# Identity products without a reader removed from TensorE's queue in every stage of a two-block network

### What does this kernel compute?

```python
def second_block(x, c, positions, ...):
    ...
    for i in range(DEPTH_2):              # 4 layers: mLSTM, window attention, HGRN2, differential attention
        mod = jnp.einsum('bd,sde->sbe', cond, ada_w[i]) + ada_b[i][:, None, :]
        shift, scale, gate = jnp.split(mod, 3, axis=-1)
        h = x * (1 + scale[0][:, None]) + shift[0][:, None]
        y = mixer_i(h, ...)
        x = layer_norm(DEEPNORM_ALPHA * x + (1 + gate[0][:, None]) * y, ln_g[i, 0], ln_b[i, 0])
        h = x * (1 + scale[1][:, None]) + shift[1][:, None]
        y = swiglu(h, ffn_w_in[i], ffn_w_out[i])
        x = layer_norm(DEEPNORM_ALPHA * x + (1 + gate[1][:, None]) * y, ln_g[i, 1], ln_b[i, 1])
    return x

def reference(x, ...):
    x = first_block(x, ...)               # x + hybrid_mixer(rms_norm(x)), then x + hier_moe(rms_norm(x))
    return second_block(x, ...)
```

### What does the change do?

The helper and all its calls are taken out, 156 products in all: 3 at the end of the first projection, 40 at the end of the gated delta rule, 5 in each of five turns of the sparse attention, 7 at the start of the mixing stage, 2, 6 and 6 in the routing, 15 at the start of the second block, 16 at the end of the HGRN2 mixer, and 9 in each of the four layer tails. The call of the woven attention had a count of 0. All waits, products and transposes that somebody reads keep their order.

```diff
-def stir(k, pe, bank, count):
-
-    for _ in range(count):
-        pe.matmul(k.ps[:, bank, 0:P], k.ident[:], k.ident[:], start=True, stop=True)
...
@@ project
-            if stirs:
-                for j in range(2):
-                    pe.wait_ge(drained[j], turn[j][-1])
-                stir(k, pe, 4 * (1 - turn[0][-1] % 2), stirs)
...
@@ first hidden features of the second block
-            stir(k, pe, 0, 15)
             open_features(k, pe, lambda kt: (hs, splits_for(kt)))
...
@@ layer tail
             def turn_norm(site, t):
                 for i in range(8):
-                    if i == 0 and not site and t == (not early):
-                        stir(k, pe, 0, 9)
                     if i % 4 == 0:
                         pe.wait_ge(normed, 4 * site + 2 * t + i // 4 + 1)
...
@@ routing
-            stir(k, pe, 5, 2)
...
-            stir(k, pe, 5, 6)
             pe.wait_ge(q["picked"], 1)
...
-            stir(k, pe, 5, 6)
             pe.wait_ge(q["high"], NT)
...
@@ end of the gated delta rule
             for t in range(NT):
                 pe.wait_ge(gb.g.drained[t], len(gb.g.chunks))
-            stir(k, pe, 0, 40)
...
@@ sparse attention, turn
             if i in (2, 12, 13, 14, 15):
                 pe.wait_ge(q["biased"], i + 1)
-                stir(k, pe, 4 + i % 3, 5)
             pe.wait_ge(q["raised"], i + 1)
...
@@ mixing
-            stir(k, pe, 0, 7)
             for _ in tail.pe(pe):
                 pass
...
@@ end of the HGRN2 mixer
-                stir(k, pe, 0, 16)
                 for i in range(8):
                     if i % 4 == 0:
                         pe.wait_ge(q["gated"], i // 4 + 1)
```

More of the change, by code:

```diff
@@ L486, in feed_forward_pieces, with project @@
     return pieces
-def project(k, name, finish, feature_major=False, also=(), beside=None, between=None, stirs=0, opening=None, taken=None,
+def project(k, name, finish, feature_major=False, also=(), beside=None, between=None, opening=None, taken=None,
             later=0, aside=False):
@@ L3380, in conv_and_adds @@
                     return {**short_conv(k, B, st), **adds(0, 1, 3, 4, 5, 6, 8, 9, 10, 11)}
-                project(k, "sc_in", features_to(k, B.u), True, stirs=3, between=fetches(0, (5, 6, 7, 8, *range(10, 19))),
+                project(k, "sc_in", features_to(k, B.u), True, between=fetches(0, (5, 6, 7, 8, *range(10, 19))),
                         beside=lambda st, drained, landed: adds(*range(1, 10)), later=1,
@@ L3785, in pe_turns @@
                 pe.wait_ge(self.placed, len(self.preps))
-                stir(self.k, pe, 2, self.stirs)
             if self.lam is None:
```

### What does the profiler show before the change?

The page is one execution under the profiler, slowest core; times in us unless marked ns, Lnnn a source line. Parts: engine busy times, 40 slices in busy tenths (PEclk is TensorE's granted clock), DMA queues, the critical chain, the costliest instruction groups (busy, mean ns, idle before and its releaser), DMA issues. The chain is left out here.

```text
span 2204.4 us, 31046 instructions
## 1 busy us (share of the span) xinstructions
PE 2072.6 (94%) x12551; PEld 1567.8 (71%) x12551; DVE 1375.2 (62%) x1947; ACT 824.3 (37%) x1070; POOL 145.7 (7%) x246
## 2 busy tenths in 40 slices
PE   7999989999999988999999899999989999999997
PEld 7888767644433333887887878888877887887886
DVE  6996687411211111667887768876877887767445
ACT  4453244311111110444343653344644333554442
POOL 2100100000000000001111001110000110000000
PEclk9999999999999999999999999999999999999999
DMA  8945654799999999546996449985446995536651
GB/s 293 311 136 167 186 178 129 311 421 420 420 421 420 421 420 409 191 146 211 381 351 222 135 135 364 350 297 164 139 150 189 369 347 183 176 106 200 191 186 62
DMA packets 282177, 567.87 MB, mean 258 GB/s; under 512 B 62112, under 2 KB 175136, under 8 KB 257456
## 3 DMA queue, kind: packets, MB, share of 16 engines
q1 hardware_dynamic: 260752, 490.21, 62.5%
q0 software_dynamic: 21280, 75.63, 9.3%
HBM read 564.71 MB, written 1.05 MB: 257 GB/s over the span
## 5 line engine op out<-in xcount | busy, mean ns | idle before, releaser
L324 PE MATMUL ps<-st_hi,sb_h_hi 128*128 128x512 f32 (+1 forms) x728 | 272.4, 374 | 11.3 <-DVE sb_h_lo L1211 4.6
L326 PE MATMUL ps<-st_hi,sb_h_lo 128*128 128x512 f32 (+1 forms) x728 | 264.9, 364 | 0.0
L325 PE MATMUL ps<-st_lo,sb_h_hi 128*128 128x512 f32 (+1 forms) x728 | 264.7, 364 | 0.0
L1891 PE MATMUL ps<-es_raw,moe_hg 128*64 128x512 f32 x904 | 223.9, 601 | 12.6 <-DMA es_raw<-in_w_expert_gate_dram 9.5
L324 PE MATMUL ps<-ring_hi,sb_h_hi 128*128 128x512 f32 (+1 forms) x504 | 192.8, 382 | 7.2 <-DVE hg_QF L4096 3.6
L326 PE MATMUL ps<-ring_hi,sb_h_lo 128*128 128x512 f32 (+1 forms) x504 | 189.1, 375 | 0.0
L325 PE MATMUL ps<-ring_lo,sb_h_hi 128*128 128x512 f32 (+1 forms) x504 | 189.0, 375 | 0.0
L296 DVE TENSOR_TENSOR st_lo<-ring_raw,st_hi 128x2048 fp32r<-128x2048 f32 (+1 forms) x66 | 148.9, 2256 | 42.7 <-ACT st_hi L286 42.7
L296 DVE TENSOR_TENSOR st_lo<-st_raw,st_hi 128x2048 fp32r<-128x2048 f32 x64 | 146.3, 2288 | 30.3 <-ACT st_hi L286 30.3
L324 PEld LDWEIGHTS ps<-st_hi,sb_h_hi 128*128 128x128 f32 x728 | 138.9, 191 | 36.9 <-issue 9.9
L1891 PEld LDWEIGHTS ps<-es_raw,moe_hg 128*64 128x64 f32 x904 | 69.9, 138 | 125.0 <-issue 123.2
(11 more groups left out here) (771 smaller groups left out, 4139.3 us busy)
## 6 DMA issues: line engine op xcount, KB each, us to landing
t_aw<-in_ada_w_dram POOLq DMA_DIRECT2D x144, 512.0 KB, 6.3
es_raw<-in_w_expert_up_dram SPq DMA_DIRECT2D x58, 1024.0 KB, 26.4
es_raw<-in_w_expert_gate_dram SPq DMA_DIRECT2D x55, 1024.0 KB, 26.2
es_raw<-in_w_expert_down_dram SPq DMA_DIRECT2D x55, 1024.0 KB, 26.4
st_raw<-in_ffn_w_in_dram SPq DMA_DIRECT2D x90, 512.0 KB, 5.6
ring_raw<-in_ffn_w_in_dram SPq DMA_DIRECT2D x86, 512.0 KB, 6.1
ring_raw<-in_ffn_w_out_dram SPq DMA_DIRECT2D x23, 1024.0 KB, 7.0
st_raw<-in_ffn_w_out_dram SPq DMA_DIRECT2D x21, 1024.0 KB, 7.4
```

The source lines that it names most:

```text
L324: pe.matmul(out, a_hi, b_hi, start=start, stop=False, skip_group_check=True)
L325: pe.matmul(out, a_hi, b_lo, start=False, stop=False, skip_group_check=True)
L326: return pe.matmul(out, a_lo, b_hi, start=False, stop=stop, skip_group_check=True)
L1891: last = pe.matmul(ps[h * SL:(h + 1) * SL, bank, :], M.hg[p // 2 % 2][:, kt, at:at + SL], w[h][:, kt - a, :], start=kt == 0, stop=kt == 7, ...
```

### How fast was the old version?

| | before |
|---|---|
| time, median of 3 runs | 2215.81 us (2208.98 to 2216.48) |
| time of the profiled execution | 2206.2 us |
| its span | 2204.4 us |
| TensorE (PE) busy | 2072.6 us, 94% |
| VectorE (DVE) busy | 1375.2 us, 62% |
| ScalarE (ACT) busy | 824.3 us, 37% |
| DMA, mean over the span | 258 GB/s |
| mean granted TensorE clock | 0.986 of full speed |
| records of `stir` (L344) on PE | 312, median 275 ns each, from 51.5 to 2001.6 us |
| idle time of PE just before them | 8.4 us |

### Did it help?

The edit hardly moved the run time (+0.24%).

Without the identity products the kernel took 2218.05 us (median of 12 runs, 2213.34 to 2221.56) against 2212.98 us of the kernel before (12 runs, 2206.39 to 2216.48): ratio 1.0024, 95% interval 1.0013 to 1.0035. It is slower by 5.3 us by the ratio (0.0024 x 2213), somewhere between 2.9 and 7.7 us. The profiled executions are 2204.4 us (before) and 2213.9 us (after) long. They lie 9.5 us apart, more than the medians do, because the profiled execution of before (2206.2 us) was quicker than the median of its kernel by 6.8 us.

What follows compares the result with a forecast made beforehand. The prediction took TensorE to bound the kernel. Clock falls of 8.5 to 12 us, less 6 us of queueing that comes back, gave +2.5 to +6 us, so 2220 us, between 2209 and 2231 us.

Steps and rivals of the forecast that it cites:

- The first step: End of the gated delta rule: 40 products fill 9.10 us; removal brings the meeting hardly nearer, leaves TensorE idle over 9 us.
- Queueing in three layer tails: Tails of the second, third and fourth layers: transposes queue behind nine products taking 2.25 us; 1.3 us back for each.
- The sparse attention and the mixing stage: Both places together give 2 us of queueing back, as VectorE is mostly busy there anyway.
- Falls of the clock: After emptied gaps TensorE's clock falls to 0.50; five to seven falls at 1.7 us cost 8.5 to 12 us.
- the five named places: Falls expected at gated delta rule, second block's start, first layer's tail, HGRN2 mixer's end and both routing waits.
- The rival: Clock holds through gaps shorter than 4 us, only the long one costs 1.7 us, 6 us come back: about 2211.5 us.

### Why was the prediction right, and what was off in it?

**The outcome.** The forecast was 2220 us, a change of +2.5 to +6 us, from 8.5 to 12 us of lost clock less 6 us of queueing that comes back. Measured were 2218.05 us and +5.3 us (ratio 1.0024, interval 1.0013 to 1.0035). The main cause is TensorE's clock: without the identity products the mean granted clock of the runs fell from 0.982 to 0.972, and products behind the emptied waits ran at little more than half pace (the first twelve behind the gated delta rule took 4.89 us and not 2.87). Taking out only the 129 products that stand outside the tails of layers 2 to 4 made the kernel 8.4 us slower (interval 5.3 to 11.3), with a clock of 0.973. Taking out only the other 27, in those tails, made it 6.4 us faster (4.0 to 8.8), with a clock of 0.983, about as before. The whole change is the sum of these opposite effects.

**The first step, that most of the products' time is slack.** It held. Taking the 40 products out of the end of the gated delta rule brought the engines' meeting behind them no nearer (to 0.01 us), and TensorE idled 9.36 us in their place, where over 9 us were forecast.

**Queueing in three layer tails, forecast 1.3 us each.** The forecast was that transposes queued behind nine identity products in each tail and would start earlier without them. The mechanism was right and the size too small: the three gained 1.70, 2.01 and 1.87 us, 5.6 us where 3.9 us were forecast. The error was the earliest start of the first transpose, put at 1303.2 us, which is 1.0 us behind the start of VectorE's writing of their operand (1302.17 us). It starts 0.69 us behind it (2.54 us before the change), as soon as the first of four parts is written. ScalarE reads what the first transposes leave and starts 1.7 us earlier, too.

**The sparse attention and the mixing stage, forecast 2 us back.** This step failed in sign. The stretch grew by 2.72 us in the kernel after, and by 3.33 us in both kernels that took only products in short gaps out. The forecast counted products that stood ahead of ready work and left out the clock. What their absence gave back in the sparse attention was 0.3 us at the first of five groups of products and nothing at the next three, where VectorE's instructions kept their distances to 0.01 us until the clock fell. With them gone TensorE waited 0.25, 1.03 and 2.22 us between small products, the clock fell to 0.50 for 13 us, and the transposes, the sparse attention's last products and the mixing's first ones ran at half pace (eight records of transposes took 1.94 us for 1.06, a product's record 0.63 us for 0.40).

**Falls of the clock, forecast five to seven at 1.7 us.** The mechanism was right, that a fall of the clock follows an emptied wait; one price for all was wrong. Behind the gated delta rule the first twelve products lost 2.0 us. The start of the second block lost 1.4 us, the routing 0.7 us, the first layer's tail 0.6 us, the end of HGRN2 0.3 us: 5.0 us for the five named places, where 8.5 to 12 us were forecast. The routing's share is uncertain, as that stretch grew by 1.84 us in a kernel that kept the products there and lost those of the sparse attention, the mixing and the first projection. A fall costs its lost work only where the work at the low clock is what sets the end; in the last three places waits for VectorE or the weights follow the slow products, which is a reading of the traces and was not tested by itself. The averages say the same. Over the runs the clock lost 24 us more of full speed than before (0.0283 x 2216 us against 0.0177 x 2211 us), while its price in time was 8.4 us by the kernel without the 129 products, and 10.9 us if the 5.6 us of the tails are added to the 5.3 us of the whole change.

**How far the sum was luck.** In part it was. Against the forecast the tails gave 1.7 us more, the mixing stage and the sparse attention cost 4.7 us more (+2.7 for -2), and the five named places cost 3.5 to 7 us less. These errors largely cancel, so a total inside the forecast does not bear out each of its terms.

**The rival: the clock holds through gaps under 4 us, so only the long one costs, and the kernel gets faster, to about 2211.5 us.** It did not come to that. Waits of 1 to 2.2 us in a row brought the clock down in the sparse attention, and that was the dearest place of all. But a gap below 4 us does not always end in a fall. At the start of the second block a gap of 3.55 us did in two kernels, and in a third, with the same gap, the clock stood at 1.00 over the next 4 us and the stretch lost nothing. The Trainium skill, "TensorE: Matmul & The Clock Gate", Part 1 on the clock gate, puts it that "the default state is throttled, and activity releases the throttle". By that rule, the trace agrees: at the gated delta rule the grant was 0.50 from inside the 9.36 us gap until some 4.5 us of products had run.

**What stays open.** The touched places add up to +2.1 us in the two traces, and the runs say +5.3 us (2.9 to 7.7). Some falls of the clock come in stretches that nothing changed, at other places in other executions. In 32 runs of the kernel before, the mean clock went from 0.979 to 0.985 and the time from 2207.4 to 2220.2 us, and the two are correlated at -0.83. One trace of each kernel can't tell whether the change adds to these falls, or whether the difference is chance. Nor was it shown why a kernel with only the 49 products of the short gaps removed had a wait of 4.00 us between the last expert and the second block; a packet of the DMA queue named "instruction" fell inside it. That such a wait can come from removing instructions elsewhere means that a part of any difference here may be of this kind, and no run excludes it.

### What carries over to other kernels?

Products that nobody reads have two effects, and each site has to be judged by itself: as activity in a wait they keep TensorE's clock up, and as entries of the queue they hold up whatever gets ready behind them. Keep those whose last one is issued before the awaited data arrives, and take out those that still run when it does and whose gap is short (1.7 us here): taking out 27 of 156 gave 6.4 us, taking out all cost 5.3 us. Price a fall of the clock by the work that stands on the path right behind it, and look at rows of short waits as well as at the one long gap.

### What did the runs show of the hardware?

- A TensorE that is busy by its records can lose its clock. With 144 one-column products in the queue in place of 40 identity products it was busy for 8.00 of 8 us at a clock of 1.00, and then, still busy in every window, at 0.50. The Trainium skill, "TensorE: Matmul & The Clock Gate", section "HAM oscillation", speaks of idle gaps of the engine; the trace agrees for the gap of 9.36 us, and here one-column products brought the clock down without any gap.
- A row of short waits can cost as much as a long one: 1.0 and 2.2 us of idle time in the sparse attention ended in 13 us at 0.50, while 1.7 us in a layer tail, behind dense products, left the clock at its level.
- The same gap can end either way: 3.55 us at the start of the second block were followed by a fall of the clock in two traces and by a clock of 1.00 in a third.
- The same program's time varies with its clock: 2207.4 to 2220.2 us and 0.985 to 0.979 over 32 runs, so a difference of 5 us between two single traces says little.
- Taking 49 products out came with a wait of 4.00 us without a shown cause some 470 us behind the last of them; it was 0.49 us before. With 35 of them out, all but the routing's, it was 0.37 us.
